# Row gathers of an oct of experts spread between that oct's own weight chunks

**Profiler page.** How to read it: one execution, slowest core, us unless ns; L and a number is a source line. 1 busy time by engine, 2 the same in 40 slices (tenths; PEclk the granted TensorE clock), 3 DMA queues, 4 the chain that set the end, 5 groups by cost and what they waited for, 6 DMA issues and landing times.

```text
span 1087.2 us, 15034 instructions
## 1 busy us (share of the span) xinstructions
PE 946.6 (87%) x5770; PEld 519.4 (48%) x5770; DVE 540.2 (50%) x1247; ACT 340.9 (31%) x725; POOL 91.3 (8%) x90
## 2 busy tenths in 40 slices
PE   3899998999869889999869998799949899989982
PEld 1475676554535434353226667564445434344321
DVE  5524315785563342423666344495674242523548
ACT  2211012461313424342331213263223433324331
POOL 0150000101300000000016000000310000000000
PEclk9999999999869999999997999999969999999987
DMA  9978999403487899999937124013198699999961
GB/s 319 365 302 341 421 385 379 188 20 155 190 338 311 346 420 412 422 411 421 418 113 265 52 80 158 16 43 111 64 382 365 231 422 420 396 421 383 422 253 61
DMA packets 47507, 305.03 MB, mean 281 GB/s; under 512 B 5971, under 2 KB 6228, under 8 KB 14644
## 3 DMA queue, kind: packets, MB, share of 16 engines
q1 hardware_dynamic: 40524, 275.67, 62.7%
q0 software_dynamic: 6208, 26.06, 6.7%
q10 hardware_dynamic: 688, 2.17, 0.7%
HBM read 298.93 MB, written 4.95 MB: 280 GB/s over the span
## 4 chain that ended last, share of the span: by engine, by line
PE 73%; DVE 12%; DMA 9%; issue 3%; ACT 2%; SPq 1%; ACTq 0%; DVEq 0%
PE bank L1049 18%; PE bank L937 8%; PE bank L1028 7%; DMA ring<-in_moe_gate_up 6%; PE bank L771 6%; PE bank L750 4%; PE bank L1137 4%; PE bank L679 4%; PE bank L782 3%; DMA ring<-in_w_mod 2%; PE bank L880 2%; PE bank L647 2%; PE bank L823 2%; PE bank L661 2%; PE bank L812 1%
## 5 line engine op out<-in xcount | busy, mean ns | idle before, releaser
L937 PE MATMUL bank<-ring,act_t 128*128 128x512 f32 x192 | 84.1, 594 | 0.0
L1049 PE MATMUL bank<-ring,arena 128*32 128x512 f32 x480 | 60.9, 626 | 24.9 <-DMA ring<-in_moe_gate_up 13.6
L1028 PE MATMUL bank<-sel,h_hi 128*128 128x384 f32 x192 | 70.3, 366 | 9.4 <-DVE sel L2068 9.4
L1484 ACT ACTIVATE arena<-bank 128x384 f32<-128x384 f32 x64 | 31.5, 491 | 129.0 <-PE bank L1028 129.0
L1137 PE MATMUL bank<-y_hi,selT 128*128 128x512 f32 x144 | 63.0, 438 | 7.1 <-DVE y_lo L2130 6.7
L1028 PE MATMUL bank<-sel,h_lo 128*128 128x384 f32 x192 | 67.0, 349 | 0.0
L2130 DVE SCALAR_TENSOR_TENSOR y_lo<-bank,region_v,y_hi 128x512 fp32r<-128x512 f32 x48 | 34.6, 748 | 53.0 <-ACT y_hi L1506 53.0
L1137 PE MATMUL bank<-y_lo,selT 128*128 128x512 f32 x144 | 57.6, 400 | 0.0
L937 PEld LDWEIGHTS bank<-ring,act_t 128*128 128x128 f32 x192 | 35.8, 190 | 43.6 <-issue 43.6
L1137 PEld LDWEIGHTS bank<-y_hi,selT 128*128 128x128 f32 x144 | 27.8, 193 | 53.5 <-DVE y_lo L2130 28.4
L771 PE MATMUL bank<-act_t,ring 128*128 128x384 f32 x160 | 52.3, 487 | 0.0
(11 more groups left out here) (351 smaller groups left out, 1741.5 us busy)
## 6 DMA issues: line engine op xcount, KB each, us to landing
ring<-in_moe_gate_up SPq DMA_DIRECT2D x60, 1024.0 KB, 9.7
region_k<-in_moe_gate_up SPq DMA_DIRECT2D x40, 1024.0 KB, 9.1
ring<-in_w_mod SPq DMA_DIRECT2D x33, 1024.0 KB, 9.2
ring<-in_moe_down SPq DMA_DIRECT2D x32, 1024.0 KB, 10.5
arena<-in_moe_down SPq DMA_DIRECT2D x28, 1024.0 KB, 9.6
arena<-in_moe_gate_up SPq DMA_DIRECT2D x16, 1024.0 KB, 11.4
ring<-in_w_in SPq DMA_DIRECT2D x9, 1024.0 KB, 13.0
ring<-in_w_out SPq DMA_DIRECT2D x8, 1024.0 KB, 5.2
```

Source lines behind the costliest of these rows:

```text
L937: mm = pe.matmul(ps[2 * t + half][:, :], act_t[:, 2 * c + k, t * P:(t + 1) * P], w[:, k, half * 512:(half + 1) * 512], start=(c == 0 and k ...
L1028: mm = pe.matmul(ps[gather_bank(o, k)][:, 0:TOK], src[:, t, k * P:(k + 1) * P], sel[:, t, :, :].rearrange("p v n -> p (v n)"), start=(t == ...
L1049: return pe.matmul(out[r, :], stationary[:, r], moving, start=start, stop=stop, tile_position=(0, UNIT * j), skip_group_check=True)
L1484: act.activation(xg[:, first:first + VISITS, k, :], ps[gather_bank(o, k)][:, 0:TOK].rearrange("p (v n) -> p v n", n=P), ACT.Copy)\
```

**Starting point.**

- median of 3 runs: 1084.74 us (1083.73 to 1085.54)
- profiled execution, its own time: 1089.13 us
- its span: 1087.2 us
- mean granted TensorE clock: 0.947 of full speed
- TensorE matmuls busy: 946.6 us (87%)
- VectorE busy: 540.2 us (50%)
- ScalarE busy: 340.9 us (31%)
- bytes moved by DMA: 305.03 MB, mean 281 GB/s
- gathers, line 1028: 384 matmuls, 70.3 + 67.0 us

**Task.**

```python
def hier_moe(h, p):
    t = h.reshape(B * L, D)
    g_logits = (t @ p['moe_w_gr'] + p['moe_b_gr']).astype(F32)
    g_idx = jnp.argmax(g_logits, -1)
...
    top_v, top_i = lax.top_k(e_in, MOE_TOP_K)
    dense_w = jnp.sum(jax.nn.one_hot(flat, MOE_N_EXPERTS, dtype=F32) * top_w[..., None], 1).astype(t.dtype)
    gate = jnp.einsum('td,edf->tef', t, p['moe_w_gate'])
    up = jnp.einsum('td,edf->tef', t, p['moe_w_up'])
    hid = jax.nn.silu(gate) * up * dense_w[..., None]
    return jnp.einsum('tef,efd->td', hid, p['moe_w_down']).reshape(B, L, D)
```

**Patch.** The gathers keep their number and size and get other places. Pieces 0 and 1 of the next oct are gathered between G6 and G7 of the oct before (for oct 1 they stay where they were). Pieces 2, 3 and 4 are gathered behind G0 and G1 of their own oct. Pieces 5, 6 and 7 are held (`HELD = 5`) until the first half's sums of the oct before have left the banks, and are gathered around D2. The copies on ScalarE move with them. VectorE builds the selection of the next oct later, since the present one is in use for longer, and the waits follow.

```diff
@@ -170,6 +170,7 @@
 SUM_BANKS = (6, 7, 3)
+HELD = 5
@@ TensorE: gather, place_weights, choices, scatter @@
                 if o > 1 and k < 3:
                     pe.wait_ge(e["acc"], SUMS * (OCTS * l + o - 1))
+                if o > 0 and k == HELD:
+                    pe.wait_ge(e["acc"], SUMS * (OCTS * l + o - 1) + TT)
...
                 if v == 0:
                     pe.wait_ge(s["tgt"], at("tgt", l))
                     if o > 0:
-                        pe.wait_ge(e["x_out"], K8 * (OCTS * l + o + 1))
+                        pe.wait_ge(e["x_out"], K8 * (OCTS * l + o) + HELD)
...
-                    pe.wait_ge(e["x_out"], K8 * (OCTS * l + min(o + 2, OCTS)))
+                    pe.wait_ge(e["x_out"], K8 * (OCTS * l + o + 1) + (HELD if o + 1 < OCTS else 0))
...
+                if i == VISITS and o + 1 < OCTS:
+                    pe.wait_ge(e["x_out"], K8 * (OCTS * l + o + 2))
@@ TensorE: the order @@
             gate_up(0, K8 - 1)
-            for k in range(2, K8):
-                gather(1, k)
             for o in range(1, OCTS):
-
-                def ahead(*pieces):
-                    if o + 1 < OCTS:
-                        for k in pieces:
-                            gather(o + 1, k)
-
                 gate_up(o, 0)
-                place_weights(o, 0)
+                gather(o, 2)
                 gate_up(o, 1)
+                gather(o, 3)
+                gather(o, 4)
                 turns(o - 1)
                 choices(o - 1, 0)
+                place_weights(o, 0)
                 place_weights(o, 1)
                 place_weights(o, 2)
                 down(o - 1, 0)
...
                 gate_up(o, 3)
+                gather(o, 5)
                 down(o - 1, 2)
+                gather(o, 6)
+                gather(o, 7)
                 down(o - 1, 3)
...
                 gate_up(o, 5)
-                ahead(0, 1)
                 gate_up(o, 6)
-                ahead(2, 3, 4)
+                if o + 1 < OCTS:
+                    gather(o + 1, 0)
+                    gather(o + 1, 1)
                 gate_up(o, 7)
-                ahead(5, 6, 7)
@@ ScalarE: the order @@
             copy(K8 - 1)
-            for k in range(2, K8):
-                gathered(1, k)
             for o in range(1, OCTS):
                 silu(o - 1)
                 copy(c)
+                gathered(o, 2)
                 copy(c + 1)
+                gathered(o, 3)
+                gathered(o, 4)
                 turned(o - 1)
...
                 for n in range(5, 8):
                     copy(c + n)
+                for k in range(HELD, K8):
+                    gathered(o, k)
                 y_high(o - 1, 3)
...
                 copy(c + 9)
-                ahead(0, 1)
                 copy(c + 10)
-                ahead(2, 3, 4)
+                if o + 1 < OCTS:
+                    gathered(o + 1, 0)
+                    gathered(o + 1, 1)
                 copy(c + 11)
-                ahead(5, 6, 7)
@@ VectorE: the order @@
                 summed(o - 1, 0)
                 copy(c + 5)
+                copy(c + 6)
+                copy(c + 7)
                 if o + 1 < OCTS:
+                    dve.wait_ge(e["x_raw"], K8 * (OCTS * l + o + 1))
                     pick(o + 1, (0,))
-                copy(c + 6)
+                y_rest(o - 1, 3)
+                y_rest(o - 1, 4)
                 if o + 1 < OCTS:
                     pick(o + 1, (1,))
-                copy(c + 7)
-                y_rest(o - 1, 3)
-                y_rest(o - 1, 4)
                 copy(c + 8)
```

**Predicted.** The weight stream and TensorE were taken to nearly bound each other in the expert stage. Gains of 5.5 us in layer 1 and 8.2 us in layer 2, less 2 us, gave 11.7 us: 1073 us, 1065.5 to 1081 in 8 of 10 cases.

**Outcome.** Faster: a run takes 1.2% less time than it did.

The changed kernel takes 1070.47 us (median of 4 runs, 1064.8 to 1074.68) against 1085.14 us for the kernel before beside it: a ratio of 0.9881 (95% interval 0.9833 to 0.9928), and the medians lie 14.7 us apart. The ratio is not the quotient of the two medians (that would be 0.9865); taken of 1085.14 us it is a gain of 12.9 us, with 7.8 to 18.1 as its interval. Forecast were 1073 us, within 1065.5 to 1081. A second comparison, with more runs, gave 0.9875 (0.9823 to 0.9928), 13.6 us; its medians lie 14.1 us apart.

A forecast was written before the change was run, and what follows sets the result against it.

The forecast's parts named there:

- What bounds the stage: In the expert stage, the weight stream and TensorE were said to nearly bound each other; no size given.
- The gap at the start: Start of oct 1: weight stream idle while TensorE gathers six pieces, 4.3 us in layer 1, 4.2 us in layer 2.
- The activation that queues behind the copies: Start of oct 1: ScalarE's activation of oct 0 queues behind copies of the gathered pieces; no size of its own.
- TensorE's wait for the gated values: Expert stage: 5.6 us in three waits, the longest 2.8, should shrink as no copies stand ahead of the activation.
- The dips of later octs: Stream dips after three last gathers: estimated 0.6 us in layer 1, 2 us in layer 2, for each of two octs.
- The deduction of 2 us for new waits: At the half: 2 us taken off, as DMA wait is 2.4 us an oct against 6.5 us of gathers moved.
- The feared end at 1093 us: Last oct's six gathers lengthen it by 4.1 us in each layer, new waits eat the gain; chance of slower 0.09.

**Why the prediction was right.**

By the medians the kernel got 14.7 us faster (1085.14 to 1070.47 us), by the ratio 12.9 us (0.9881, interval 0.9833 to 0.9928, which is 7.8 to 18.1 us); a second comparison gave 13.6 us. 11.7 us were forecast.

**The main cause: the weight stream no longer idles at the start of oct 1.** A slot is requested again once its chunk is consumed. In the kernel before, TensorE had to gather six pieces of oct 1 (6.52 us) and then wait for oct 0's activation before it could consume oct 1's first chunk, which was finished 17.8 us behind the start of oct 1's first gather; now it is 9.6 us. In the 30 us from that gather the stream moved 305 and 303 GB/s in layers 1 and 2 before, and 371 and 379 after, which is 4.7 + 5.4 = 10.1 us of streaming at its full 420 GB/s. With oct 1's gathers alone moved the kernel gained 9.1 us (ratio 0.9916, 0.988 to 0.9952); with those of octs 2 and 3 alone moved it gained 0.4 us (ratio 0.9996, 0.9962 to 1.0031).

The measured time goes with the closed part of that gap through every variant. The gains are by ratio, with the distance of the medians in brackets:

| what was done | stream, first 30 us of oct 1, layers 1 and 2 | worth at 420 GB/s | stream in the 130 us behind | measured gain |
|---|---|---|---|---|
| nothing (before) | 305, 303 GB/s | | 417, 408 GB/s | |
| octs 2 and 3 spread, oct 1 in a block | 304, 304 | 0 | 421, 421 | 0.4 us (2.9) |
| activation ahead of the copies, gathers unmoved | 341, 342 | 5.4 us | 417, 418 | 6.5 us (7.0) |
| oct 1's block halved | 350, 348 | 6.4 us | 407, 417 | 7.5 us (8.9) |
| oct 1 alone spread | 375, 377 | 10.3 us | 414, 411 | 9.1 us (8.5) |
| the whole change | 371, 379 | 10.1 us | 420, 420 | 12.9 us (14.7) |
| the whole change, second comparison | 375, 378 | 10.4 us | 420, 420 | 13.6 us (14.1) |

Each gain by ratio is known to 3 to 6 us either way, so the table bears the order of the variants more than the single microsecond.

**What bounds the stage: said rightly.** The prediction called the weight stream and TensorE nearly equal bounds. After the change it is the stream: with half of the gather matmuls of octs 1 to 3 left out of the changed kernel, the time was 1068.88 us (ratio 0.9892, 0.9848 to 0.9936), not to be told from the time with them, at 420 GB/s in both. These matmuls are some 26 us of TensorE's time, as a block of 36 takes 6.52 us. The Trainium skill, in "DMA: Bandwidth & Descriptors", section "Where 436 GB/s comes from", puts the ceiling of a core's 16 ports at 435.2 GB/s. The trace agrees as far as it goes: a share of 1.01 with 420 GB/s over 130 us, so there is little left above it. The same section of the Trainium skill takes the side of the HBM, about 358 GB/s, to bind transfers between HBM and SBUF; this core's weight stream measured 420 GB/s, and the measurement decides.

**The gap at the start: right, and undersized.** It was read from two windows of 5 us in layer 1 and one in layer 2, as 4.3 and 4.2 us. Those windows cut off its edges, in layer 2 most: by bytes moved over 30 us from the same instruction it is 4.7 and 5.4 us, 10.1 instead of 8.5 us.

**The activation that queues behind the copies: right, and larger than thought.** It was named as part of the start, with no price of its own. With every gather unmoved and only that order changed on ScalarE the kernel gained 6.5 us (ratio 0.994, 0.991 to 0.997), and the stream took back about half of the gap, 5.4 of 10.1 us. In layer 1 the first chunk was finished 2.6 us earlier and the stream gained 2.6 us; with the block halved it was 3.2 us earlier and the stream gained 3.2 us. So each microsecond ahead of the slot's release was one of idle stream, until the gap is closed: the whole change finishes the chunk 8.2 us earlier and gains 4.7 us of stream. TensorE's wait for the gated values, which was to shrink, did so by little: from 5.6 us to 2.8 + 1.9 us in the same stretch of layer 1.

**The dips of later octs: seen in the stream, not settled in the time.** An estimated 0.6 and 2 us for each of two later octs, 5.2 us in all, were added for them. The stream bears the size out: 417 and 408 GB/s over the 130 us before, 420 after, is 0.9 + 3.7 = 4.6 us; and with oct 1 alone spread it was 414 and 411, again 4.6 us short of the whole change, which measured 3.8 and 4.5 us more than that variant by ratio. But moving only the gathers of octs 2 and 3 removed the dips too (421 GB/s) and gained 0.4 us, 4.1 at most. The intervals overlap, so it stays open how much of the gain is theirs, and whether they give it only once the first gap is closed.

**The deduction of 2 us for new waits: not found.** Six gathers of each oct now stand ahead of chunks of the first half, where TensorE had only 2.4 us an oct to spare, and 2 us were taken off for it. The stream doesn't idle for them: it runs at 420 GB/s over the 130 us that hold the later octs. The gathers wait for nothing but the selection, 9.4 us in the whole launch both before and after, so no wait of the held pieces for the sums shows. The feared end at 1093 us, the last oct lengthened by its own six gathers, didn't come: from oct 1's first gather to the layer's last scatter matmul it was 216.5 and 220.2 us before, and 209.7 and 209.6 us after.

So the mechanism was the right one, and that the total came near is in part luck. The start was 1.6 us too small and 2 us were taken off for nothing that was seen. If the later octs are worth what the stream says, these two are nearly the whole error, 10.1 + 4.6 = 14.7 us by bytes against 11.7 us forecast. If they are worth the 0.4 us of their own run, the term for them was too large by most of 5.2 us, the errors cancelled, and 3 to 4 us of the whole change (12.9 and 13.6 us against 9.1 + 0.4) have no cause that a run shows.

**What to carry to other kernels.**

Where weights stream through a few slots, ask of every stretch of work on the consumer not how long it is but how long it delays the next slot's release. Here a block of 6.5 us and the wait behind it cost about 5 us of stream a layer, and the same gathers cost nothing that could be seen a few chunks later. Follow the release back through all engines: here half of the gap came from an activation queued behind copies on another engine, and a change of that engine's order alone took it away. Once one gap is closed, look for the next: with oct 1 alone spread, the dips of the later octs still stood in the stream. And price such a gap by bytes moved over a stretch that starts at the same instruction in both traces, wide enough to hold its edges.

**What the runs showed of the hardware.**

Executions of one kernel spread more than the first three told: the kernel before ran from 1074.33 to 1089.75 us over 16 runs in one comparison. Part of it arises ahead of any code that the change touches (the first gather of layer 1 starts between 305.08 and 311.2 us). Part is the granted clock. At the start of layer 2's last down projection, behind 5 us in which TensorE was busy for 3.4 to 3.5 us, it was 1.00 over 5 us in one execution of the changed kernel and 0.56 in another, and the same sixteen products took 1.92 and 3.57 us. So the clock there belongs to the execution and not to the change. A single pair of profiles overstated the gain (24.3 us of span for 14.7 us of median).

One matmul of a gather has a mean of about 0.35 us in the profile, yet a block of 36 takes 6.52 us, 0.18 us for each: neighbours overlap, and the sum over a group of rows is about twice the time that leaving the group out gives back.

The stream of 2 MB chunks ran at 420 GB/s over 130 us, of which TensorE was busy for 123 us.
